# One product for the turned slot matrix and the gates, two early expert slabs, and a new order at the last pair

### What is the reference?

```python
N_EXPERTS = 16; D_EXPERT = 256        # two experts chosen for each token
...
gates = jnp.sum(jax.nn.one_hot(top_idx, N_EXPERTS, dtype=jnp.float32) * weights[..., None], 1)
h = jnp.einsum('td,edf->tef', t, w_gate_up)
a = jax.nn.silu(h[..., :D_EXPERT]) * h[..., D_EXPERT:] * gates[..., None].astype(h.dtype)
y = jnp.einsum('tef,efd->td', a, w_down)
```

### Which lines change?

The two fp32 transposes and the gates' fp32 products of a pair become one fp32r product for each half of the tokens: `in_slot` against a 256-column table that holds an identity and the gates in a high and a low part; ScalarE adds up the parts by an accumulating copy. The first two slabs of a layer get buffers of their own (half of `xg`), and the ring begins with the third slab. At the end of the queue, the second slab of the next stage is loaded behind the last expert slab and no longer ahead of it. At the last pair, the splits of the next stage's second slab move behind the copy of the turned activations, one half ahead of each half of the last outputs.

```diff
-MOE_RING = 3 * RING + 2
-RAW_SLOT, WHI_SLOT, WLO_SLOT, BLOCK_SLOT, XT_SLOT = (4, 5, 10), (6, 8, 0), (7, 9, 1), 2, 3
+MOE_RING, MOE_FIRST = 3 * RING + 2, 2
+RAW_SLOT, WHI_SLOT, WLO_SLOT, BLOCK_SLOT, XT_SLOT = (2, 3, 8), (4, 6, 9), (5, 7, 10), 0, 1
...
+def moe_place(s):
+
+    return (MOE_RING + s, 0) if s < MOE_FIRST else ((s - MOE_FIRST) % MOE_RING, (s - MOE_FIRST) // MOE_RING)
...
+        pick = sb("pick", [P, 3 * P], F32R)
+        picked = [pick[:, 0:2 * P], pick[:, P:3 * P]]
+        gate_hi, gate_lo = ([pick[:, o + n:o + n + NE] for o in (0, 2 * P)] for n in (0, NE))
...
-        moe = [None] * MOE_RING
+        moe = [None] * MOE_RING + [xg[:, 1, 4 * i:4 * i + 4, :].rearrange("p k n -> p (k n)") for i in range(MOE_FIRST)]
...
+                for s in range(MOE_FIRST):
+                    number = slab_number(0, S1, l, S1_OUT)
+                    expert_slab(s, lambda: sp.wait_ge(slab_done.sem, number + (1 + RING)))
...
-                for s in range(MOE_RING, MOE):
-                    if s >= MOE - 2:
-                        after_experts(l, s - (MOE - 2))
+                for s in range(MOE_FIRST + MOE_RING, MOE):
+                    if s == MOE - 2:
+                        after_experts(l, 0)
                     expert_slab(s, lambda: moe_done(sp, l, s - MOE_RING))
+                after_experts(l, 1)
...
                     for ch in range(NC):
-                        nc.tensor.transpose(bank[5][:, ch * P:ch * P + P], to[ch], ident)
-                    for ch in range(NC):
-                        i = nc.tensor.matmul(bank[5][:, T:T + 2], to[ch], gates[:, ch, 2 * p:2 * p + 2], start=ch == 0, stop=ch == 1)
+                        i = nc.tensor.matmul(bank[5][:, ch * T:ch * T + T], to[ch], picked[ch], start=True, stop=True)
                     i.then_inc(F["slot"].sem, 1)
...
                         for e, r in enumerate((slice(0, CAP), slice(CAP, P))):
-                            nc.scalar.activation(slot_gates[r, p:p + 1], bank[5][r, T + e:T + e + 1], ACT.Copy)
-                        nc.scalar.activation(of_slot[p], bank[5][:, 0:T], ACT.Copy).then_inc(F["of_slot"].sem, 1)
+                            parts = bank[5][r, :].rearrange("p (c n e) -> p c n e", c=4, e=NE)[:, 0::3, 0:2, 2 * p + e]
+                            nc.scalar.activation(gate_parts[r, :].rearrange("p (c n) -> p c n", c=NC), parts, ACT.Copy, accum_out=slot_gates[r, p:p + 1])
+                        nc.scalar.activation(of_slot[p], bank[5][:, P:3 * P], ACT.Copy).then_inc(F["of_slot"].sem, 1)
                         for nh in range(2) if p else ():
-                            if p == PAIRS - 1:
-                                following(1, (nh,))
                             down_hi(p - 1, nh)
                     for nh in range(2):
+                        following(1, (nh,))
                         down_hi(PAIRS - 1, nh)
...
+                if l == 0:
+                    for n in range(3):
+                        nc.vector.tensor_copy(pick[:, n * P:n * P + P], ident)
...
-                tt(gates, gates, grec.unsqueeze(2).to_broadcast([P, NC, 16]), ALU.mult).then_inc(F["gates"].sem, 1)
+                step(tt(gates, gates, grec.unsqueeze(2).to_broadcast([P, NC, 16]), ALU.mult))
+                for ch in range(NC):
+                    nc.vector.tensor_copy(gate_hi[ch], gates[:, ch, :])
+                dve.drain()
+                for ch in range(NC):
+                    i = tt(gate_lo[ch], gates[:, ch, :], gate_hi[ch].bitcast(F32), ALU.subtract)
+                i.then_inc(F["gates"].sem, 1)
...
-                        if p == PAIRS - 1:
-                            following(1, (0,))
                         if p:
                             down_lo(p - 1, 0)
                         wait(F, "aT", l, p + 1)
...
-                    following(1, (1,))
                     for nh in range(2):
+                        following(1, (nh,))
                         down_lo(PAIRS - 1, nh)
```

More of the change, by code:

```diff
@@ L85, in moe_uses @@
 def moe_uses(slot):
-    return len(range(slot, MOE, MOE_RING))
+    return len(range(MOE_FIRST + slot, MOE, MOE_RING)) if slot < MOE_RING else 1
+def moe_place(s):
+    return (MOE_RING + s, 0) if s < MOE_FIRST else ((s - MOE_FIRST) % MOE_RING, (s - MOE_FIRST) // MOE_RING)
 S2_Q = 3 * NU2
@@ L241, in program @@
         xT = sb("xT", [P, DK, T])
-        xs_hi, xs_lo = sb("xs_hi", [P, NC, DK, P], F32R), sb("xs_lo", [P, NC, DK, P], F32R)
+        with ExitStack() as taken:
+            xs_hi, xs_lo = (taken.enter_context(nc.sbuf_tensor("sb_" + name, [P, NC, DK, P], F32R)) for name in ("xs_hi", "xs_lo"))
+        xT2, _ = sb("xT2", [P, DK, T]), sb("under_xs_lo", [P, DK, T])
         in_slot = sb("in_slot", [P, NC, NE, CAP], F32R)
@@ L310, in program @@
         all_aT = xg_flat[:, 2048:4096].rearrange("p (b e n) -> p b e n", b=2, e=2)
-        xT2 = xg_flat[:, 4096:6144].rearrange("p (k t) -> p k t", k=DK)
         def scratch():
@@ L342, in program @@
         rden = take(16)
-        slot_gates = take(PAIRS)
+        slot_gates, gate_parts = take(PAIRS), take(4)
         bank = [ctx.enter_context(nc.psum_tensor(f"bank{i}", [P, 512], F32)) for i in range(8)]
@@ L375, in program @@
         first_ss, first_rstd = signal("first_ss"), signal("first_rstd")
-        moe_in = [signal(f"moe_in{i}", 16 * moe_uses(i)) for i in range(MOE_RING)]
+        moe_in = [signal(f"moe_in{i}", 16 * moe_uses(i)) for i in range(MOE_RING + MOE_FIRST)]
         F = {}
@@ L450, in last_use @@
         def last_use(slot):
-            return slot + MOE_RING * (moe_uses(slot) - 1)
+            return MOE_FIRST + slot + MOE_RING * (moe_uses(slot) - 1)
         WIDTH1 = {2: (2 * 288, 2 * 288), 3: (2 * 288, 2 * 288), 6: (2 * 288, 288), 7: (2 * 288, 288),
@@ L539, in expert_slab @@
                         p, n = PAIRS, 4 + s % 2
-                    dst = moe[s % MOE_RING][:, :]
+                    slot = moe_place(s)[0]
+                    dst = moe[slot][:, :]
                     if n < 4:
@@ L547, in expert_slab @@
                     free()
-                    sp.dma_start(dst, w).then_inc(moe_in[s % MOE_RING].sem, 16)
-                expert_slab(BLOCK_SLOT, lambda: sp.wait_ge(F["weighted"].sem, F["weighted"].after(l, RH)))
+                    sp.dma_start(dst, w).then_inc(moe_in[slot].sem, 16)
+                expert_slab(MOE_FIRST + BLOCK_SLOT, lambda: sp.wait_ge(F["weighted"].sem, F["weighted"].after(l, RH)))
                 for i in range(RING):
                     number = slab_number(0, S1, l, S1 - RING + i)
-                    expert_slab(RAW_SLOT[i], lambda: sp.wait_ge(lo_made.sem, number * 2 + (2 + 2 * RING)))
+                    expert_slab(MOE_FIRST + RAW_SLOT[i], lambda: sp.wait_ge(lo_made.sem, number * 2 + (2 + 2 * RING)))
+                for s in range(MOE_FIRST):
+                    number = slab_number(0, S1, l, S1_OUT)
+                    expert_slab(s, lambda: sp.wait_ge(slab_done.sem, number + (1 + RING)))
                 for i in range(RING):
                     number = slab_number(0, S1, l, S1 - RING + i)
-                    expert_slab(WHI_SLOT[i], lambda: sp.wait_ge(slab_done.sem, number + (1 + RING)))
-                    expert_slab(WLO_SLOT[i], lambda: None)
-                expert_slab(XT_SLOT, lambda: sp.wait_ge(F["logit"].sem, F["logit"].after(l, 8)))
+                    expert_slab(MOE_FIRST + WHI_SLOT[i], lambda: sp.wait_ge(slab_done.sem, number + (1 + RING)))
+                    expert_slab(MOE_FIRST + WLO_SLOT[i], lambda: None)
+                expert_slab(MOE_FIRST + XT_SLOT, lambda: sp.wait_ge(F["logit"].sem, F["logit"].after(l, 8)))
                 for i, name in enumerate(("ln2_g", "ln2_b")):
@@ L1185, in expert_slabs @@
                     for n in (s, s + 1):
-                        pe.wait_ge(moe_in[n % MOE_RING].sem, moe_in[n % MOE_RING].after(l, 16 * (n // MOE_RING + 1)))
-                    return [moe[n % MOE_RING] for n in (s, s + 1)]
+                        slot, use = moe_place(n)
+                        pe.wait_ge(moe_in[slot].sem, moe_in[slot].after(l, 16 * (use + 1)))
+                    return [moe[moe_place(n)[0]] for n in (s, s + 1)]
                 streams = (slice(0, CAP), slice(CAP, P))
@@ L1211, in pair_slots @@
                 def pair_slots(p):
-                    to = [in_slot[:, ch, 2 * p:2 * p + 2, :].rearrange("p e n -> p (e n)").bitcast(F32) for ch in range(NC)]
+                    to = [in_slot[:, ch, 2 * p:2 * p + 2, :].rearrange("p e n -> p (e n)") for ch in range(NC)]
                     if p == 0:
```

### Where does the old version spend its time?

One profiled execution on the slowest core, in us unless ns is written; L12 is line 12 of the kernel. 1 busy time (PEld: TensorE's weight loads), 2 busy tenths in 40 slices (PEclk: granted clock), 3 DMA queues, 4 the chain that ended last, 5 costly groups with the idle time before them and its releaser, 6 DMA issues.

```text
span 1560.3 us, 20467 instructions
## 1 busy us (share of the span) xinstructions
PE 1534.0 (98%) x7540; PEld 1172.8 (75%) x7540; DVE 834.8 (54%) x1115; ACT 706.2 (45%) x1147; POOL 89.0 (6%) x159
## 2 busy tenths in 40 slices
PE   8999999999999999999999999999999999999998
PEld 7886444877544688888888888888888888888886
DVE  4675215476422755555667555555555556755554
ACT  5662112684212444445474544454444536554443
POOL 2320000050000000001000000000000020000000
PEclk9999999999999999999999999999999999999999
DMA  7536997446699655556435555546555652655551
GB/s 242 204 134 258 400 420 279 169 166 229 277 414 413 218 185 185 196 182 214 136 136 180 197 188 188 188 142 214 183 188 189 213 171 100 211 189 187 188 189 56
DMA packets 165986, 328.31 MB, mean 210 GB/s; under 512 B 8874, under 2 KB 106896, under 8 KB 152992
## 3 DMA queue, kind: packets, MB, share of 16 engines
q1 hardware_dynamic: 164992, 323.52, 59.2%
q0 software_dynamic: 928, 3.89, 0.8%
HBM read 326.33 MB, written 1.05 MB: 210 GB/s over the span
## 4 chain that ended last, share of the span: by engine, by line
PE 93%; DVE 2%; ACT 2%; DMA 1%; issue 1%; DVEq 1%; POOL 0%; SPq 0%; POOLq 0%; ACTq 0%
PE bank L440 23%; PE bank L442 23%; PE bank L441 23%; PE bank L1206 7%; PE bank L1254 3%; PE bank L839 1%; PE bank L1166 1%; PE bank L1167 1%; PE bank L1262 1%; PE bank L1263 1%; DMA sb_xT<-exp_w_down 1%; PE bank L916 1%; PE bank L868 1%; DMA sb_raw<-w_in 1%; PE bank L1005 1%
## 5 line engine op out<-in xcount | busy, mean ns | idle before, releaser
L436 DVE TENSOR_TENSOR sb_wlo<-sb_raw,sb_whi 128x1024 fp32r<-128x1024 f32 (+2 forms) x419 | 483.5, 1197 | 339.2 <-ACT sb_whi L429 331.9
L429 ACT ACTIVATE sb_whi<-sb_raw 128x1024 fp32r<-128x1024 f32 (+2 forms) x419 | 408.2, 1028 | 314.0 <-PE bank L442 304.0
L440 PE MATMUL bank<-sb_whi,sb_op_hi 128*128 128x512 f32 (+2 forms) x1216 | 475.8, 391 | 6.3 <-DVE sb_op_lo L1996 3.5
L442 PE MATMUL bank<-sb_whi,sb_op_lo 128*128 128x512 f32 (+2 forms) x1216 | 468.2, 385 | 0.0
L441 PE MATMUL bank<-sb_wlo,sb_op_hi 128*128 128x512 f32 (+2 forms) x1216 | 467.5, 384 | 0.0
L440 PEld LDWEIGHTS bank<-sb_whi,sb_op_hi 128*128 128x128 f32 x1216 | 229.0, 188 | 53.2 <-issue 4.3
L442 PEld LDWEIGHTS bank<-sb_whi,sb_op_lo 128*128 128x128 f32 x1216 | 228.8, 188 | 46.3
L441 PEld LDWEIGHTS bank<-sb_wlo,sb_op_hi 128*128 128x128 f32 x1216 | 229.1, 188 | 42.8
L440 PE MATMUL bank<-sb_whi,sb_lat_hi 128*128 128x512 f32 (+2 forms) x456 | 175.7, 385 | 1.0 <-DVE sb_wlo L436 1.0
L442 PE MATMUL bank<-sb_whi,sb_lat_lo 128*128 128x512 f32 (+2 forms) x456 | 174.5, 383 | 0.0
L441 PE MATMUL bank<-sb_wlo,sb_lat_hi 128*128 128x512 f32 (+2 forms) x456 | 174.4, 382 | 0.0
(11 more groups left out here) (265 smaller groups left out, 1334.4 us busy)
## 6 DMA issues: line engine op xcount, KB each, us to landing
sb_raw<-ffn_w SPq DMA_DIRECT2D x264, 512.0 KB, 4.4
sb_moe<-exp_w_gate_up SPq DMA_DIRECT2D x50, 1024.0 KB, 8.7
sb_raw<-w_in SPq DMA_DIRECT2D x84, 512.0 KB, 4.7
sb_moe<-exp_w_down SPq DMA_DIRECT2D x26, 1024.0 KB, 8.5
sb_raw<-w_out SPq DMA_DIRECT2D x32, 512.0 KB, 4.4
sb_per_block<-exp_w_gate_up SPq DMA_DIRECT2D x8, 1024.0 KB, 7.8
sb_xT<-exp_w_gate_up SPq DMA_DIRECT2D x6, 1024.0 KB, 9.4
sb_xT<-exp_w_down SPq DMA_DIRECT2D x4, 1024.0 KB, 10.9
```

The source lines that it names most:

```text
L429: nc.scalar.activation(h, r, ACT.Copy).then_inc(hi_made.sem, 1)
L436: nc.vector.tensor_tensor(o, r, h.bitcast(F32), ALU.subtract).then_inc(lo_made.sem, 1)
L440: nc.tensor.matmul(ps, hi, wh, start=first, stop=False)
L442: return nc.tensor.matmul(ps, lo, wh, start=False, stop=last)
```

### How fast was the old version?

| what | value |
|---|---|
| median of 3 runs | 1560.71 us (1559.91 to 1561.31) |
| the profiled execution's own time | 1562.19 us |
| its span in the trace | 1560.3 us |
| TensorE (PE) busy | 1534.0 us, 98% |
| VectorE (DVE) / ScalarE (ACT) busy | 834.8 us / 706.2 us |
| experts of the first layer, in the trace | about 149 to 267 us |
| experts of the second layer, in the trace | about 407 to 524 us |
| chain that ended last | PE 93%, DVE 2%, ACT 2%, DMA 1% |

### What was expected?

The prediction took TensorE to set the time where the change acts, with weights streaming at the DMA's limit. 4.2 us saved less 1.6 us of new waits gave 2.6 us, so 1558.1 us, range 1555.4 to 1561.0 us.

### Did it help?

The kernel needs nearly the same time, 0.21% less.

The kernel takes 1557.57 us (median of 12 runs, 1556.78 to 1558.14) against 1560.72 us before (12 runs, 1559.89 to 1562.24): ratio 0.9979, 95% interval 0.997 to 0.9988. That is 3.15 us less, and by the interval between 1.9 and 4.7 us.

What follows compares the result with a forecast made beforehand.

Steps and rivals of the forecast that it cites:

- The joint product takes about 0.45 us and saves 0.26 us a pair: Experts' stage, TensorE: two fp32r products of 256 columns, about 0.45 us, replace 0.71 us per pair, saving about 0.26 us.
- All 16 pairs save: Experts' stages of both layers: each of 16 pairs saves about 0.26 us on TensorE, 4.2 us in all.
- The early slabs count for nothing: Start of the experts' stage: the two early slabs only fill a gap ahead of the first pair, counted as nothing.
- The second layer's saving is not lost in the wait for the last slab: Second layer's last down-projection: its slab lands about 2.5 us sooner, so TensorE's saving is not lost waiting for it.
- The split halves ahead of the last outputs cost 0.8 us a layer: Last pair: 1.22 us split halves on VectorE before the low parts, and a later following slab, add 0.8 us per layer.
- The sum: Whole kernel: 4.2 us saved less 1.6 us of new waits gives 2.6 us saved, nearly all in the experts' stage.
- The slower case, a next slab that lands too late: Last pair: ScalarE, waiting for the following slab, delays outputs over 3 us in both layers, 1562.5 us; slower by over 0.2%: 0.12.

### Why the prediction came out as it did

The main cause of the 3.15 us is TensorE's own time in the joint product. Before, each pair of experts spent 0.71 us on two fp32 transposes and the gates' fp32 products; after, 0.43 us on two fp32r products of 256 columns. With the joint product alone the kernel took 1558.33 us against 1561.82 us, 3.49 us less (ratio 0.9979), and with everything but the joint product 1562.29 us, no gain (ratio 1.0003, 0.9994 to 1.0012). From the second pair to the last down-projection the stage is TensorE's: but for one copy on VectorE, and before the change a wait of 1.0 us for the last slab in the second layer, its chain is one TensorE instruction after another, so what is taken from a pair's products comes off the end.

The Trainium skill (FP8 and Floating Point Precision, TensorE Precision Notes) says that a true fp32 product takes four passes through the array. The trace agrees: a pair's sixteen fp32 products of 512 columns in its up-projection, two at a time, took 7.02 us, 0.88 us for each two, where an fp32r product of 512 columns took 0.23 us, about a quarter. (The trace has two instructions for each such fp32 product, so the chain counts 32.)

The prediction went point by point like this:

- **The joint product takes about 0.45 us and saves 0.26 us a pair: right.** It took 0.43 us, and pairs 2 to 8 saved 1.94 us in each layer, 0.277 us a pair.
- **All 16 pairs save: wrong by two.** The first pair of each layer took 11.06 us before and 11.10 and 11.09 us after. It has no down-projection of an earlier pair behind its product. Before, its chain just stayed on TensorE; with the shorter product it goes through ScalarE and VectorE. In the trace of the changed kernel, first layer:

```profile
155.96 0.38 ACT sb_unit_work L1793
156.34 0.21 ACT sb_small L1797 x2
...
156.74 0.20 ACT sb_small L1797
156.95 0.39 ACT sb_lat_hi L1798
...
157.45 0.68 DVE sb_unit_work L2302
158.12 0.53 DVE sb_xg L2289
...
158.70 0.50 PE bank L1180
```

  The timelines of ScalarE at this place, before and after:

```profile
157.25 0.34 ACT L1783 ACTIVATE sb_small<-bank 64x1 f32<-64x1 f32 x2 [0.23 <-PE bank L1223]
...
156.56 0.17 ACT L1797 ACTIVATE sb_small<-bank 64x4 f32<-64x4 f32 x1
156.74 0.20 ACT L1797 ACTIVATION_READ_ACCUMULATOR sb_small<-bank 64x1 f32 x1
```

  ScalarE used to wait 0.23 us for the gates' products; now it starts at once, but each of its two accumulating copies (L1797) brings a second instruction that reads the accumulator, 0.19 to 0.20 us. With plain copies in their place, which leave out the sum over a gate's parts, the first pair took 10.79 us, 0.27 us less than before, as much as each other pair saves. So the term was 14 x 0.277 = 3.9 us and not 4.2 us.
- **The early slabs count for nothing: right.** With them back in the ring every part of both stages was the same to 0.01 us. In the first layer the two early slabs went out at 115.1 us, ahead of the first pair; back in the ring, the two slabs that have to wait for a place went out at 153.4 us, and TensorE waited for no expert slab either way.
- **The second layer's saving is not lost in the wait for the last slab: right, and more.** That wait, 1.0 us before, went away, which the sum had left out. It is the load order that does this: with the next stage's second slab loaded ahead of the last expert slab again, TensorE waited 0.97 and 1.1 us for that slab. The slab was to land 2.5 us sooner; with everything but the joint product it landed 3.1 us sooner in the stage than before. The fear behind the step, that a stream at the DMA's limit would otherwise swallow TensorE's saving there, was put too strongly: with the joint product alone, in the old load order, the wait was 0.9 us and did not grow, as the slab landed 2.0 us sooner as well. Only some 0.3 us was lost, in the first layer.
- **The split halves ahead of the last outputs cost 0.8 us a layer: the mechanism was right, the size was not.** It was 0.43 us in the first layer and 0.39 us in the second. In the first, the last low part ran at 259.40 us behind a split half of 1.23 us, and the last scatter waited until 260.14 us. The part of the 0.8 us that was meant for the late landing of the next stage's slab did not come: ScalarE's splits waited for no DMA behind the turned activations. The room for it is small, though: in the run with plain copies ScalarE waited 1.79 us for that slab in the second layer, and the last scatter stood 0.82 us in place of 0.34 us.
- **The sum** was 4.2 - 1.6 = 2.6 us. The traces have 3.9 + 1.0 - 0.8 - 0.1 = 4.0 us in the two stages (the 0.1 us is the first pairs'), and the timed runs 3.15 us with an interval from 1.9 to 4.7 us. Against the traces the sum missed the 1.0 us of the removed wait and counted 0.8 us too much for the new ones, and it counted 0.3 us too much for the product. That 2.6 us lies as near the timed 3.15 us as it does is in part luck: the misses leave the sum 1.4 us below the traces, and the timed interval holds both.
- **The slower case, a next slab that lands too late, is real but was held off by the order.** With the splits put back ahead of the copy of the turned activations, and the new load order kept, ScalarE waited 2.96 us for that slab in the first layer, and the kernel took 1565.04 us against 1561.82 us before (ratio 1.0023, 1.0014 to 1.0032). The new load order and the new split order thus belong together: together they are worth little (the stages with the whole change are 0.36 us shorter in the traces than with the product alone, which the timed runs do not resolve), and the load order without the split order loses 7.8 us in the stages.

### What carries over to other kernels?

Where the chain is one engine throughout, price a change by that engine's rows for the new shape, but look at the first turn of the loop by itself: with less work to overlap, it may be bound by another engine, and the saving stops there. A load moved ahead of another can move the wait to the one that lost its place; move what waits for it as well, and check both in the trace. A buffer filled earlier, with the ring as deep as before, was worth nothing here.

### What was not expected of the hardware?

An accumulating copy on ScalarE is two instructions in the trace: the copy of 64x4 elements (0.17 us) and a read of the accumulator (0.19 to 0.20 us). With plain copies the first pair was 0.31 us shorter.

An idle stretch of TensorE cost more than itself. With the new load order, but the splits in the old place, TensorE stood still for 2.74 us in the first layer and 3.06 us in the second, and the granted clock was 0.50 (1.2 GHz) when it went on; the products of the last down-projection then took 5.01 and 5.05 us, in place of 3.58 us in the kernel before, so each idle stretch brought some 1.4 us more. The Trainium skill (TensorE: Matmul & The Clock Gate, Part 1) says that the clock gate halves TensorE's clock after idleness and that activity releases it again. The trace agrees: in the first layer the clock was 0.50 right behind the idle stretch, and 1.00 from 262 us on, after TensorE had gone on at 258.18 us.
